# Sum of squares of the RMSNorms moved into the loops that produce their inputs

## The chip, the cores and the metric

The kernel runs as one program on the 8 NeuronCores of one Trainium2 chip, each core with its own two prompt streams and two running streams; the cores exchange nothing. The metric is the device time of the slowest core, in microseconds (us).

## The reference

One inference step of a two-layer streaming encoder with model width 1024. Layer 0 is a Mamba-2 (SSD) mixer and a SwiGLU FFN, layer 1 is banded attention and a SwiGLU FFN; a shared K/V is made between them. Every sub-layer stands between two RMSNorms, and this is what the change is about:

```python
def rmsnorm(x, w):
    xf = x.astype(jnp.float32)
    y = xf * lax.rsqrt(jnp.mean(xf * xf, axis=-1, keepdims=True) + EPS)
    return (y * w.astype(jnp.float32)).astype(x.dtype)
...
        if layer < N_A:
            mp, ... = ssd_mixer(rmsnorm(xp, nw[0]), ...)
        else:
            kp, vp = shared_kv(xp, kv_norm_w, w_kv)      # rmsnorm(x, kv_norm_w) @ w_kv
            qp = rmsnorm(xp, nw[0]) @ attn_w_q[i]
            mp = prompt_band_attention(qp, kp, vp, ...) @ attn_w_o[i]
        xp = xp + rmsnorm(mp, nw[1])
        xp = xp + rmsnorm(swiglu(rmsnorm(xp, nw[2]), ffn_w_in[layer], ffn_w_out[layer]), nw[3])
```

The same is done for the running streams (xs). Prompt: 16 streams of 2048 frames; running: 16 streams of 64 frames.

## The kernel before

**Tiles and stages.** A core works through ten tiles one after the other: four tiles of 512 frames for each of its two prompt streams, then two tiles of 64 frames (T = 512 or 64). Activations lie transposed, 1024 features as 8 chunks of 128 partitions by T columns: `xT` is the residual stream in f32, `mT` the output of a sub-layer in f32, `ub` and `u2` normed inputs in bf16, `ynorm` (16 chunks) the gated SSD output, `OT` (the same memory) the attention output, `hid` (22 chunks) the FFN's hidden layer. A tile goes through load (transposes), norm0, dt, four groups of input projection, SSD blocks and gated norm, outproj, post0, ffn0, kvq (K, V and Q projections), attn, oproj, its residual update, ffn1 and store. Weights come as slabs from a bf16 copy in DRAM into four rotating buffers, two slabs ahead of use; in the first tile GpSimd's DMA queue writes this copy as it goes (`cast_slab`).

**Order.** Each engine runs its instructions in the order in which the Python code adds them (`Sched.add`); semaphores wait on the last writer and the readers of each 64-byte stretch of SBUF, of each PSUM bank as a whole. An instruction that waits holds up all that follow on its engine. PSUM banks for results come in rotation from `nps()`, banks 0 to 5 (0 to 3 during attention, which accumulates in 4 to 7).

**The output projections.** outproj makes mT chunk by chunk: 8 chunks with 16 matmuls of 128x512 each, then a copy from PSUM to mT, on ACT for even chunks and on DVE for odd ones. The FFN's second half is the same with 22 matmuls per chunk, oproj with 8. The matmuls of the next chunk stand right behind those of the last one.

**norm_r (L552).** For each of n chunks a square from f32 into one of two bf16 buffers `sq`, on ACT, POOL and DVE in turn, and a matmul with an all-ones matrix that adds it up over partitions in one bank. Then ACT takes Ln and Exp to get the inverse root `rA` in all partitions. It is called 12 times per tile: norm0 over xT, four gated norms over 4 chunks, three norms over xT (before ffn0, kvq, ffn1) and four over mT (in `post_residual`, L784).

**post_residual** runs norm_r over mT and then, for each of 8 chunks, a scalar_tensor_tensor on DVE into the single buffer `tmpn` (line L400) and a tensor_tensor add into xT (L396), the add on POOL for even chunks and on DVE for odd ones.

Matmuls of every kind carry line L380, transposes L384, ACT's activations L392, two-input operations L396, copies L415 (ACT) and L416, DMAs L375: these are lines of helpers.

Of the kernel before, what the change touches and what calls it, by code (L numbers as in the profile page):

```python
# [10 lines left out]
AF = mybir.ActivationFunctionType  # L11

D = 1024
# [9 lines left out]
EPS = 1e-6  # L23
# [21 lines left out]
class Sched:  # L45
# [37 lines left out]
    def add(self, eng, fn, reads=(), writes=(), dma=False):  # L83
        op = Op(eng, fn, dma)
        op.idx = len(self.ops[eng])
        op.phase = self.phase
        rk = []
        for r in reads:
            rk.extend(self.keys(r))
        wk = []  # L90
        for w in writes:
            wk.extend(self.keys(w))
        deps = []
        for k in rk:
            w = self.lastw.get(k)
            if w is not None:
                deps.append(w)
        for k in wk:
            w = self.lastw.get(k)
            if w is not None:  # L100
                deps.append(w)
            deps.extend(self.readers.get(k, ()))
        need = {}
        for d in deps:
            if d.dma:
                key = (d.eng, d.dsem)
                if self.dwaited[eng].get(key, 0) < d.dval:
                    self.dwaited[eng][key] = d.dval
                    op.dwaits.append((d.eng, d.dsem, d.dval))
            else:  # L110
                if d.eng == eng and eng == "pe":
                    continue
                if need.get(d.eng, -1) < d.idx:
                    need[d.eng] = d.idx
        for e2, idx in need.items():
            if self.waited[eng][e2] < idx:
                self.waited[eng][e2] = idx
                p = self.ops[e2][idx]
                p.needs_inc = True
                op.waits.append(p)  # L120
        if dma:
            n = self.dcount[eng]
            self.dcount[eng] = n + 1
            op.dsem = n % self.NDSEM
            op.dval = 16 * (n // self.NDSEM + 1)
            if n >= self.NDSEM:
                key = (eng, op.dsem)
                if self.dwaited[eng].get(key, 0) < op.dval - 16:
                    self.dwaited[eng][key] = op.dval - 16
                    op.dwaits.append((eng, op.dsem, op.dval - 16))  # L130
        for k in rk:
            self.readers.setdefault(k, []).append(op)
        for k in wk:
            self.lastw[k] = op
            self.readers[k] = []
        self.ops[eng].append(op)
        return op
# [46 lines left out]
def build(n_ptiles=4, with_sample=True, dbg=None, upto='all', upto_s=None):  # L184
# [80 lines left out]
    ps = [est.enter_context(nc.psum_tensor("psb%d" % i, [128, 512], F32)) for i in range(8)]  # L265
# [6 lines left out]
    def nps():  # L272
        b_ = ps[prot[0] % rot[0]]
        prot[0] += 1
        return b_

    xT = alloc([8, 512], F32)
# [18 lines left out]
    rA = alloc([512], F32)  # L296
# [4 lines left out]
    class Ar:  # L301
        def __init__(self, start):
            self.p = start
# [75 lines left out]
    def mm(out, lhsT, rhs, start=True, stop=True):  # L379
        return S.add("pe", lambda e: e.matmul(out, lhsT=lhsT, rhs=rhs, start=start, stop=stop),  # L380
                     reads=[lhsT, rhs], writes=[out])
# [4 lines left out]
    def act(out, in_, func, bias=0.0, scale=1.0):  # L386
        rd = [in_]
        if not isinstance(bias, float):
            rd.append(bias)
        if not isinstance(scale, float):  # L390
            rd.append(scale)
        return S.add("act", lambda e: e.activation(out=out, in_=in_, func=func, bias=bias, scale=scale),  # L392
                     reads=rd, writes=[out])

    def tt(eng, out, in0, in1, op):
        return S.add(eng, lambda e: e.tensor_tensor(out=out, in0=in0, in1=in1, op=op), reads=[in0, in1], writes=[out])  # L396
# [16 lines left out]
    def cp(eng, out, in_):  # L413
        if eng == "act":
            return S.add("act", lambda e: e.copy(out=out, in_=in_), reads=[in_], writes=[out])  # L415
        return S.add(eng, lambda e: e.tensor_copy(out=out, in_=in_), reads=[in_], writes=[out])  # L416
# [132 lines left out]

    per_tile.extend(tile_weight_list())  # L550

    def norm_r(chunks, T, Dn, rt):  # L552
        pb_ = nps()
        n = len(chunks)
        for i, c in enumerate(chunks):
            s_ = sq[i % 2]
            e = ("act", "pool", "dve")[i % 3]
            if e == "act":
                act(s_[:, 0:T], c, AF.Square)
            else:  # L560
                tt(e, s_[:, 0:T], c, c, ALU.mult)
            mm(pb_[:, 0:T], onesB[:], s_[:, 0:T], start=(i == 0), stop=(i == n - 1))
        act(lnt[:, 0:T], pb_[:, 0:T], AF.Ln, bias=EPS, scale=1.0 / Dn)
        act(rt[:, 0:T], lnt[:, 0:T], AF.Exp, scale=-0.5)

    upto_g = upto
    xloaded = [False]
# [8 lines left out]
    def run_tile(kind, b, ti, wbase, nxt=None):  # L576
# [204 lines left out]
                cp(("act", "dve")[c4 % 2], stst[:, c4 * 4:(c4 + 1) * 4, :], pb_[:, :].rearrange("p (c n) -> p c n", c=4))  # L781
            dma("sp", (ssmp_d if kind == "p" else ssms_d)[b].rearrange("(c p) n -> p c n", p=128), stst[:])

        def post_residual(lyr, j):  # L784
            norm_r([mT[:, c, 0:T] for c in range(8)], T, D, rA)
            for c in range(8):
                e_ = ew2()
                stt(e_, tmpn[:, 0:T], mT[:, c, 0:T], ncol(lyr, j, c), rA[:, 0:T], ALU.mult, ALU.mult)
                tt(e_, xT[:, c, 0:T], xT[:, c, 0:T], tmpn[:, 0:T], ALU.add)

        S.phase = 'outproj'
        for mg in range(4):
            w_ = nslab()
            for mi in range(2):
                m = mg * 2 + mi
                pb_ = nps()
                for kc in range(16):
                    mm(pb_[:, 0:T], w_[:, kc, mi * 128:(mi + 1) * 128], ynorm[:, kc, 0:T], start=(kc == 0), stop=(kc == 15))
                cp(("act", "dve")[m % 2], mT[:, m, 0:T], pb_[:, 0:T])
        if upto == 'outproj_nores':  # L800
            return len(per_tile) + wbase
        S.phase = 'post0'
        post_residual(0, 1)
        if upto == 'outproj':
            return len(per_tile) + wbase

        def ffn(lyr):
            norm_r([xT[:, c, 0:T] for c in range(8)], T, D, rA)
            for c in range(8):
                stt(ew2(), ub[:, c, 0:T], xT[:, c, 0:T], ncol(lyr, 2, c), rA[:, 0:T], ALU.mult, ALU.mult)  # L810
            for j in range(6):
                wg = nslab()
                wu = nslab()
                for mi in range(4 if j < 5 else 2):
                    m = j * 4 + mi
                    pg = nps()
                    for kc in range(8):
                        mm(pg[:, 0:T], wg[:, kc, mi * 128:(mi + 1) * 128], ub[:, kc, 0:T], start=(kc == 0), stop=(kc == 7))
                    pu = nps()
                    for kc in range(8):  # L820
                        mm(pu[:, 0:T], wu[:, kc, mi * 128:(mi + 1) * 128], ub[:, kc, 0:T], start=(kc == 0), stop=(kc == 7))
                    s_ = sg[m % 2]
                    act(s_[:, 0:T], pg[:, 0:T], AF.Silu)
                    tt("dve", hid[:, m, 0:T], s_[:, 0:T], pu[:, 0:T], ALU.mult)
            for mg in range(4):
                wA = nslab()
                wB = nslab()
                for mi in range(2):
                    m = mg * 2 + mi
                    pb_ = nps()  # L830
                    for kc in range(22):
                        w_ = wA[:, kc, mi * 128:(mi + 1) * 128] if kc < 11 else wB[:, kc - 11, mi * 128:(mi + 1) * 128]
                        mm(pb_[:, 0:T], w_, hid[:, kc, 0:T], start=(kc == 0), stop=(kc == 21))
                    cp(("act", "dve")[m % 2], mT[:, m, 0:T], pb_[:, 0:T])
            post_residual(lyr, 3)

        if upto == 'mixer':
            return len(per_tile) + wbase
        S.phase = 'ffn0'
        ffn(0)  # L840
        if upto == 'ffn0':
            return len(per_tile) + wbase
        dump("x1", xT[:, :, 0:T], (b * n_ptiles + ti) if kind == "p" else None)
# [1 line left out]
        S.phase = 'kvq'  # L845
        cur = (ti % 2) if kind == "p" else 0
        prv = 1 - cur
        norm_r([xT[:, c, 0:T] for c in range(8)], T, D, rA)
        for c in range(8):
            stt(ew2(), u2[:, c, 0:T], xT[:, c, 0:T], pcol[:, PC_KVN + c:PC_KVN + c + 1], rA[:, 0:T], ALU.mult, ALU.mult)  # L850
            stt(ew2(), ub[:, c, 0:T], xT[:, c, 0:T], ncol(1, 0, c), rA[:, 0:T], ALU.mult, ALU.mult)
# [130 lines left out]
        if upto == 'attn':  # L982
            return len(per_tile) + wbase
        S.phase = 'oproj'
        for m2 in range(2):
            w_ = nslab()
            for mi in range(4):
                m = m2 * 4 + mi
                pb_ = nps()
                for kc in range(8):  # L990
                    mm(pb_[:, 0:T], w_[:, kc, mi * 128:(mi + 1) * 128], OT[:, kc, 0:T], start=(kc == 0), stop=(kc == 7))
                cp(("act", "dve")[m % 2], mT[:, m, 0:T], pb_[:, 0:T])
        if nxt is not None and upto == 'all':
            load_x(*nxt)
        post_residual(1, 1)
        S.phase = 'ffn1'
        ffn(1)
        S.phase = 'store'
        for nb in range(NB):
            for c2 in range(2):  # L1000
# [98 lines left out]
```

How the kernel before makes its waits and increments, by code:

```python
                def body(h):  # L156
                    for op in self.ops[e]:
                        for p in op.waits:
                            h.wait_ge(esem[p.eng], p.semval)
                        for (qe, s, v) in op.dwaits:
                            h.wait_ge(dsem[qe][s], v)
                        ins = op.fn(h)
                        if op.dma:
                            ins.then_inc(dsem[e][op.dsem], 16)
                        elif op.needs_inc:
                            ins.then_inc(esem[e], 1)
                    if e in dsem:
                        n = self.dcount[e]
                        for s in range(len(dsem[e])):
                            cnt = (n - s + self.NDSEM - 1) // self.NDSEM
                            if cnt > 0:
                                h.wait_ge(dsem[e][s], 16 * cnt)
```

## Time and profile before

| | us |
|---|---|
| median of 4 runs | 8382.11 |
| the four runs | 8767.69, 8643.66, 8115.52, 8120.56 |
| profiled execution, device time | 8109.06 |
| its span, slowest core (core 0) | 8107.5 |
| spans of the 8 cores | 8068.8 to 8107.5 |
| TensorE busy in matmuls | 5215.7 (64%) |
| DVE busy | 3309.9 (41%) |
| ACT busy | 2343.1 (29%) |
| POOL busy | 1395.9 (17%) |
| granted TensorE clock, mean | 0.77 of 2.4 GHz |

The busy shares are means over stages with different limits. The granted clock is 1.0 (2.4 GHz) or 0.5 (1.2 GHz) at any moment.

### The profile page before, as it was taken

How to read it: one execution, taken by the hardware profiler on the slowest of the kernel's cores; microseconds unless marked ns; L12 is line 12 of the kernel's file. 1: busy time of each engine (PE TensorE's matmuls, PEld its weight loads, DVE VectorE, ACT ScalarE, POOL GpSimd, SP SyncE). 2: the span in 40 equal slices, each digit the busy share in tenths (PEclk: the TensorE clock that was granted, in tenths of full speed). 3: DMA queues.
4: the chain of work that ended last, by engine and by line, in shares of the span. 5: the costliest groups of instructions: out<-in, count | busy, mean ns of one | idle time of the engine just before them, and what ended most of it. 6: DMA issues, size and time to landing. Idle time of an engine off the chain costs nothing.

```text
span 8107.5 us, 89018 instructions; the slowest of 8 cores (8068.8 to 8107.5 us)
## 1 busy us (share of the span) xinstructions
PE 5215.7 (64%) x26147; PEld 2394.8 (30%) x26570; DVE 3309.9 (41%) x5154; ACT 2343.1 (29%) x5004; POOL 1395.9 (17%) x1519
## 2 busy tenths in 40 slices
PE   1567755886477846885587647774687558854535
PEld 0232322333232323332232323232233223323324
DVE  1534354244525354335525452535343552522222
ACT  1422143133413242223312341324231431312222
POOL 1320133002400031002200240013100330000000
PEclk8677876887688867886787768886788668875555
DMA  6779711312031302221131203130222112124435
GB/s 118 104 134 160 146 62 37 117 58 84 29 107 52 107 27 76 104 86 55 50 107 68 84 29 107 52 107 27 73 81 91 55 50 97 74 97 149 162 97 197
DMA packets 229383, 712.56 MB, mean 88 GB/s; under 512 B 45380, under 2 KB 129076, under 8 KB 177716
## 3 DMA queue, kind: packets, MB, share of 16 engines
q1 hardware_dynamic: 146916, 649.10, 23.3%
q0 software_dynamic: 82000, 57.74, 6.4%
q8 instruction: 231, 3.78, 0.2%
q14 instruction: 236, 1.93, 0.1%
HBM read 730.31 MB, written 96.16 MB: 102 GB/s over the span
## 4 chain that ended last, share of the span: by engine, by line
PE 50%; DVE 18%; issue 9%; ACT 8%; POOL 7%; DMA 7%; DVEq 0%; SPq 0%; another core or an unknown queue 0%; ACTq 0%; POOLq 0%
PE psb L380 47%; DVE t L400 10%; POOL t L396 7%; ACT t L392 7%; DVE t L396 6%; PE psb L384 3%; DMA t<-wscr 3%; DMA t<-sconv 2%; DVE t L975 1%; DVE t L976 1%; ACT L392 1%; DMA t<-relb 1%; DVEq L159 0%; DVE t L416 0%; DMA wscr<-win 0%
## 5 line engine op out<-in xcount | busy, mean ns | idle before, releaser
L380 PE MATMUL psb<-t,t 128*128 128x512 bf16 (+8 forms) x24665 | 4939.0, 350 | 2380.6 <-ACT t L392 1263.8
L380 PEld LDWEIGHTS psb<-t,t 128*128 128x128 bf16 (+3 forms) x25088 | 2162.1, 108 | 5154.2 <-issue 3485.3
L392 ACT ACTIVATE t<-psb 128x512 f32<-128x512 f32 (+10 forms) x2576 | 1122.2, 450 | 1951.5 <-PE psb L380 1740.1
L400 DVE SCALAR_TENSOR_TENSOR t<-t,t,t 128x512 f32<-128x512 f32 (+3 forms) x1600 | 1014.2, 666 | 1200.6 <-ACT t L392 869.9
L396 POOL TENSOR_TENSOR t<-t,t 128x512 bf16<-128x512 f32 (+4 forms) x768 | 918.3, 1209 | 1647.3 <-DVE t L396 559.5
L396 POOL TENSOR_TENSOR t<-t 128x512 bf16<-128x512 f32 (+1 forms) x280 | 263.7, 942 | 4105.3 <-DVE t L416 2894.5
L396 DVE TENSOR_TENSOR t<-t,psb 128x512 bf16<-128x512 f32 (+2 forms) x696 | 426.0, 627 | 1124.9 <-PE psb L380 1054.7
L396 DVE TENSOR_TENSOR t<-t,t 128x8 f32<-128x8 f32 (+4 forms) x776 | 501.6, 650 | 647.3 <-ACT t L392 630.3
L392 ACT ACTIVATE t<-t 128x512 f32<-128x512 f32 (+5 forms) x701 | 383.5, 547 | 1239.6 <-PE psb L380 754.0
L415 ACT COPY t<-psb 128x512 f32<-128x512 f32 (+1 forms) x494 | 256.1, 519 | 1586.6 <-PE psb L380 1028.9
L384 PE MATMUL psb<-t,t 128*128 128x128 f32 (+2 forms) x1482 | 342.9, 384 | 506.2 <-ACT t L415 221.1
L416 DVE COPY t<-psb 128x512 f32<-128x512 f32 (+4 forms) x383 | 202.5, 536 | 1109.4 <-PE psb L380 1017.9
L384 PEld LDWEIGHTS psb<-t,t 128*128 128x128 f32 (+2 forms) x1482 | 246.7, 193 | 553.2 <-issue 549.7
L396 DVE TENSOR_TENSOR t<-psb,t 128x512 bf16<-128x512 f32 (+5 forms) x602 | 312.2, 543 | 57.6 <-PE psb L384 21.8
L975 DVE RECIPROCAL t<-psb 64x512 f32<-64x512 f32 (+1 forms) x80 | 224.0, 2801 | 197.6 <-PE psb L380 196.1
L392 ACT ACTIVATE t<-t,t 128x128 bf16<-128x128 f32 (+1 forms) x544 | 171.7, 386 | 343.7 <-DVE t L396 343.7
L416 POOL COPY t<-t 128x3 f32<-128x3 f32 x288 | 125.4, 447 | 669.4 <-ACT t L415 368.7
L392 ACT ACT_TABLE_LOAD x121 | 155.2, 1283 | 256.6 <-PE psb L380 229.0
L976 DVE RECIPROCAL t<-psb 64x512 f32<-64x512 f32 (+1 forms) x80 | 223.2, 2790 | 8.3
L396 DVE TENSOR_TENSOR t<-t 128x512 bf16<-128x512 f32 (+1 forms) x200 | 187.1, 935 | 85.2 <-PE psb L380 77.9
L415 ACT CAST t<-psb 128x128 bf16<-128x128 f32 (+4 forms) x232 | 79.0, 342 | 331.1 <-PE psb L380 234.6
L392 ACT ACTIVATE t<-psb,t 128x512 f32<-128x512 f32 (+1 forms) x240 | 170.3, 710 | 0.1
(24 smaller groups left out, 414.0 us busy)
## 6 DMA issues: line engine op xcount, KB each, us to landing
t<-wscr SPq DMA_DIRECT2D x400, 1024.0 KB
t<-wscr SPq DMA_DIRECT2D x160, 704.0 KB
t<-wscr SPq DMA_DIRECT2D x80, 512.0 KB
wscr<-fin POOLq DMA_DIRECT2D x20, 1024.0 KB, 38.9
t<-xp SPq DMA_DIRECT2D x8, 2048.0 KB
yp<-t SPq DMA_DIRECT2D x8, 2048.0 KB
wscr<-fout POOLq DMA_DIRECT2D x16, 704.0 KB, 70.6
wscr<-win POOLq DMA_DIRECT2D x8, 1024.0 KB, 72.2
```

The costliest lines, as they stand in the source:

```text
L380: return S.add("pe", lambda e: e.matmul(out, lhsT=lhsT, rhs=rhs, start=start, stop=stop), reads=[lhsT, rhs], writes=[out])
L384: return S.add("pe", lambda e: e.transpose(out, in_, identF[0:n, 0:n]), reads=[in_, identF[:]], writes=[out])
L392: return S.add("act", lambda e: e.activation(out=out, in_=in_, func=func, bias=bias, scale=scale), reads=rd, writes=[out])
L396: return S.add(eng, lambda e: e.tensor_tensor(out=out, in0=in0, in1=in1, op=op), reads=[in0, in1], writes=[out])
L400: return S.add(eng, lambda e: e.scalar_tensor_tensor(out=out, in0=in0, scalar=scalar, in1=in1, op0=op0, op1=op1), reads=[in0, scalar, in1] ...
L415: return S.add("act", lambda e: e.copy(out=out, in_=in_), reads=[in_], writes=[out])
L416: return S.add(eng, lambda e: e.tensor_copy(out=out, in_=in_), reads=[in_], writes=[out])
L975: S.add("dve", lambda e, a0=a0: e.reciprocal(out=rden[64:128, 0:T], in_=a0[64:128, 0:T]), reads=[a0[64:128, 0:T]], writes=[rden[64:128, 0:T]])
L976: S.add("dve", lambda e, a1=a1: e.reciprocal(out=rden[0:64, 0:T], in_=a1[0:64, 0:T]), reads=[a1[0:64, 0:T]], writes=[rden[0:64, 0:T]])
```

## The change

`norm_r` is cut into a class `NormAcc` with three steps: the constructor takes one of PSUM banks 6 and 7 in turn, `add(c)` issues the square and the ones-matmul of one chunk, `finish` issues Ln and Exp. The engine of the square and the sq buffer go on rotating over all norms of the program instead of starting anew at each. norm0 and the gated norms still add all their chunks in one place. For the four norms over mT, `add` follows each chunk's copy in the loop of the output projection; for the three norms over xT behind a residual update, `add` follows each chunk's add in `post_residual`.

```diff
--- before.py
+++ after.py
@@ -549,19 +549,39 @@
 
     per_tile.extend(tile_weight_list())
 
-    def norm_r(chunks, T, Dn, rt):
-        pb_ = nps()
-        n = len(chunks)
-        for i, c in enumerate(chunks):
-            s_ = sq[i % 2]
-            e = ("act", "pool", "dve")[i % 3]
+    nstat = [0, 0]
+
+    class NormAcc:
+        def __init__(self, n, T):
+            self.bank = ps[6 + nstat[0] % 2]
+            nstat[0] += 1
+            self.i = 0
+            self.n = n
+            self.T = T
+
+        def add(self, c):
+            T = self.T
+            s_ = sq[nstat[1] % 2]
+            e = ("act", "pool", "dve")[nstat[1] % 3]
+            nstat[1] += 1
             if e == "act":
                 act(s_[:, 0:T], c, AF.Square)
             else:
                 tt(e, s_[:, 0:T], c, c, ALU.mult)
-            mm(pb_[:, 0:T], onesB[:], s_[:, 0:T], start=(i == 0), stop=(i == n - 1))
-        act(lnt[:, 0:T], pb_[:, 0:T], AF.Ln, bias=EPS, scale=1.0 / Dn)
-        act(rt[:, 0:T], lnt[:, 0:T], AF.Exp, scale=-0.5)
+            mm(self.bank[:, 0:T], onesB[:], s_[:, 0:T], start=(self.i == 0), stop=(self.i == self.n - 1))
+            self.i += 1
+
+        def finish(self, Dn, rt):
+            T = self.T
+            assert self.i == self.n
+            act(lnt[:, 0:T], self.bank[:, 0:T], AF.Ln, bias=EPS, scale=1.0 / Dn)
+            act(rt[:, 0:T], lnt[:, 0:T], AF.Exp, scale=-0.5)
+
+    def norm_r(chunks, T, Dn, rt):
+        a_ = NormAcc(len(chunks), T)
+        for c in chunks:
+            a_.add(c)
+        a_.finish(Dn, rt)
 
     upto_g = upto
     xloaded = [False]
@@ -781,14 +801,17 @@
                 cp(("act", "dve")[c4 % 2], stst[:, c4 * 4:(c4 + 1) * 4, :], pb_[:, :].rearrange("p (c n) -> p c n", c=4))
             dma("sp", (ssmp_d if kind == "p" else ssms_d)[b].rearrange("(c p) n -> p c n", p=128), stst[:])
 
-        def post_residual(lyr, j):
-            norm_r([mT[:, c, 0:T] for c in range(8)], T, D, rA)
+        def post_residual(lyr, j, acc_in, nxt_acc=None):
+            acc_in.finish(D, rA)
             for c in range(8):
                 e_ = ew2()
                 stt(e_, tmpn[:, 0:T], mT[:, c, 0:T], ncol(lyr, j, c), rA[:, 0:T], ALU.mult, ALU.mult)
                 tt(e_, xT[:, c, 0:T], xT[:, c, 0:T], tmpn[:, 0:T], ALU.add)
+                if nxt_acc is not None:
+                    nxt_acc.add(xT[:, c, 0:T])
 
         S.phase = 'outproj'
+        acc_o = NormAcc(8, T)
         for mg in range(4):
             w_ = nslab()
             for mi in range(2):
@@ -797,15 +820,18 @@
                 for kc in range(16):
                     mm(pb_[:, 0:T], w_[:, kc, mi * 128:(mi + 1) * 128], ynorm[:, kc, 0:T], start=(kc == 0), stop=(kc == 15))
                 cp(("act", "dve")[m % 2], mT[:, m, 0:T], pb_[:, 0:T])
+                acc_o.add(mT[:, m, 0:T])
         if upto == 'outproj_nores':
             return len(per_tile) + wbase
         S.phase = 'post0'
-        post_residual(0, 1)
+        acc_f0 = NormAcc(8, T)
+        post_residual(0, 1, acc_o, acc_f0)
         if upto == 'outproj':
             return len(per_tile) + wbase
 
-        def ffn(lyr):
-            norm_r([xT[:, c, 0:T] for c in range(8)], T, D, rA)
+        def ffn(lyr, acc_pre, nxt_acc):
+            acc_pre.finish(D, rA)
+            acc_m = NormAcc(8, T)
             for c in range(8):
                 stt(ew2(), ub[:, c, 0:T], xT[:, c, 0:T], ncol(lyr, 2, c), rA[:, 0:T], ALU.mult, ALU.mult)
             for j in range(6):
@@ -832,12 +858,14 @@
                         w_ = wA[:, kc, mi * 128:(mi + 1) * 128] if kc < 11 else wB[:, kc - 11, mi * 128:(mi + 1) * 128]
                         mm(pb_[:, 0:T], w_, hid[:, kc, 0:T], start=(kc == 0), stop=(kc == 21))
                     cp(("act", "dve")[m % 2], mT[:, m, 0:T], pb_[:, 0:T])
-            post_residual(lyr, 3)
+                    acc_m.add(mT[:, m, 0:T])
+            post_residual(lyr, 3, acc_m, nxt_acc)
 
         if upto == 'mixer':
             return len(per_tile) + wbase
         S.phase = 'ffn0'
-        ffn(0)
+        acc_kv = NormAcc(8, T)
+        ffn(0, acc_f0, acc_kv)
         if upto == 'ffn0':
             return len(per_tile) + wbase
         dump("x1", xT[:, :, 0:T], (b * n_ptiles + ti) if kind == "p" else None)
@@ -845,7 +873,7 @@
         S.phase = 'kvq'
         cur = (ti % 2) if kind == "p" else 0
         prv = 1 - cur
-        norm_r([xT[:, c, 0:T] for c in range(8)], T, D, rA)
+        acc_kv.finish(D, rA)
         for c in range(8):
             stt(ew2(), u2[:, c, 0:T], xT[:, c, 0:T], pcol[:, PC_KVN + c:PC_KVN + c + 1], rA[:, 0:T], ALU.mult, ALU.mult)
             stt(ew2(), ub[:, c, 0:T], xT[:, c, 0:T], ncol(1, 0, c), rA[:, 0:T], ALU.mult, ALU.mult)
@@ -982,6 +1010,7 @@
         if upto == 'attn':
             return len(per_tile) + wbase
         S.phase = 'oproj'
+        acc_a = NormAcc(8, T)
         for m2 in range(2):
             w_ = nslab()
             for mi in range(4):
@@ -990,11 +1019,13 @@
                 for kc in range(8):
                     mm(pb_[:, 0:T], w_[:, kc, mi * 128:(mi + 1) * 128], OT[:, kc, 0:T], start=(kc == 0), stop=(kc == 7))
                 cp(("act", "dve")[m % 2], mT[:, m, 0:T], pb_[:, 0:T])
+                acc_a.add(mT[:, m, 0:T])
         if nxt is not None and upto == 'all':
             load_x(*nxt)
-        post_residual(1, 1)
+        acc_f1 = NormAcc(8, T)
+        post_residual(1, 1, acc_a, acc_f1)
         S.phase = 'ffn1'
-        ffn(1)
+        ffn(1, acc_f1, None)
         S.phase = 'store'
         for nb in range(NB):
             for c2 in range(2):
```

## Rows read from the trace of the kernel before

**Rows 1.** The page: the span, and the chain that ended last, by engine

```profile
span 8107.5 us, 89018 instructions; the slowest of 8 cores (8068.8 to 8107.5 us)
...
PE 50%; DVE 18%; issue 9%; ACT 8%; POOL 7%; DMA 7%; DVEq 0%; SPq 0%; another core or an unknown queue 0%; ACTq 0%; POOLq 0%
```

**Rows 2.** Waits of TensorE: us in total, times, longest us

```profile
PE psb L380 <- ACT t L392: 1263.8, 412, 10.4
PE psb L380 <- POOL t L396: 514.8, 252, 11.8
```

**Rows 3.** Windows, fourth tile: us; busy (count) of PE, PEld, DVE, ACT, POOL; clock; DMA

```profile
3121.00:3149.00 28.00, 27.67 (x127) 12.68 (x129) 4.56 (x7) 4.04 (x7) 1.04 (x1) 0.99 0.64 225
...
3263.00:3301.00 38.00, 37.79 (x173) 17.07 (x175) 2.78 (x5) 2.87 (x5) 1.04 (x1) 1.00 0.53 176
...
3491.00:3498.00 7.00, 6.21 (x17) 2.44 (x19) 0.96 (x2) 0.59 (x1) 1.04 (x1) 0.56 0.00 0
```

**Rows 4.** Timeline, end of outproj, fourth tile: start us, us, engine, operation

```profile
3145.84 0.59 ACT L415 COPY t<-psb 128x512 f32<-128x512 f32 x1 [6.32 <-PE psb L380]
...
3149.37 0.69 DVE L416 COPY t<-psb 128x512 f32<-128x512 f32 x1 [6.28 <-PE psb L380]
...
3149.98 0.68 DVE L396 TENSOR_TENSOR t<-t 128x512 bf16<-128x512 f32 x1
...
3151.33 1.04 POOL L396 TENSOR_TENSOR t<-t 128x512 bf16<-128x512 f32 x1 [20.75 <-PE psb L380]
...
3152.52 1.13 PE L380 MATMUL psb<-t,t 128*128 128x512 bf16 x2 [1.12 <-POOL t L396]
...
3153.20 0.63 ACT L392 ACTIVATE t<-t 128x512 bf16<-128x512 f32 x1 [2.85 <-PE psb L380]
...
3154.98 0.58 PE L380 MATMUL psb<-t,t 128*128 128x512 bf16 x1 [0.42 <-POOL t L396]
3155.66 0.60 ACT L392 ACTIVATE t<-psb 128x512 f32<-128x512 f32 x1 [1.83 <-PE psb L380]
```

**Rows 5.** Timeline, residual update behind it and the next norm

```profile
3157.15 0.75 DVE L400 SCALAR_TENSOR_TENSOR t<-t,t,t 128x512 f32<-128x512 f32 x1 [4.23 <-ACT t L392]
3158.05 1.26 POOL L396 TENSOR_TENSOR t<-t,t 128x512 f32<-128x512 f32 x1 [3.21 <-DVE t L400]
...
3171.00 1.04 POOL L396 TENSOR_TENSOR t<-t 128x512 bf16<-128x512 f32 x1
3171.15 1.44 DVE L400 SCALAR_TENSOR_TENSOR t<-t,t,t 128x512 f32<-128x512 f32 x1 [1.51 <-POOL t L396]
...
3172.69 0.69 DVE L396 TENSOR_TENSOR t<-t,t 128x512 f32<-128x512 f32 x1
...
3179.25 0.60 ACT L392 ACTIVATE t<-psb 128x512 f32<-128x512 f32 x1 [1.89 <-PE psb L380]
```

**Rows 6.** Timeline: one ones-matmul at the full clock, fourth tile

```profile
3303.91 0.38 PE L380 MATMUL psb<-t,t 128*128 128x512 bf16 x1 [1.12 <-POOL t L396]
```

**Rows 7.** Timeline of TensorE, FFN output of the first tile

```profile
611.53 30.34 PE L380 MATMUL psb<-t,t 128*128 128x512 bf16 x129 [3.50 <-DMA t<-wscr]
643.77 2.53 PE L380 MATMUL psb<-t,t 128*128 128x512 bf16 x11 [1.91 <-DMA t<-wscr]
656.42 9.79 PE L380 MATMUL psb<-t,t 128*128 128x512 bf16 x34 [10.12 <-DMA t<-wscr]
```

**Rows 8.** Windows: behind the wait of 1.91 us, and an SSD stretch

```profile
643.70:650.00 6.30, 2.53 (x11) 1.00 (x11) 0.00 (x0) 0.00 (x0) 0.00 (x0) 1.00 1.00 107
...
3020.00:3031.00 11.00, 6.11 (x44) 3.65 (x45) 6.33 (x16) 4.07 (x11) 5.35 (x5) 0.50 0.00 0
```

**Rows 9.** Timeline, oproj of the fourth tile

```profile
3491.79 15.32 PE L380 MATMUL psb<-t,t 128*128 128x512 bf16 x57 [7.09 <-DVE t L396]
```

**Rows 10.** Timeline, outproj of the first 64-token tile: last copy, and Ln

```profile
7420.83 0.22 DVE L416 COPY t<-psb 128x64 f32<-128x64 f32 x1 [2.91 <-PE psb L380]
...
7423.41 0.23 ACT L392 ACTIVATE t<-psb 128x64 f32<-128x64 f32 x1 [0.67 <-PE psb L380]
```

## The prediction

> **What bounds the kernel now.** I began with the page. The chain that ended last puts half of the span on TensorE and shares the rest among DVE, ACT, POOL and DMA [rows 1]: the reader is to see that no engine is the bound throughout, and that TensorE sets the time where its matmuls run back to back. The list of who waited for whom names the squares' engines, ACT and POOL, as what TensorE waits for longest [rows 2]; much of the ACT sum lies in the SSD stage, which the change leaves alone, so the list does not say what a norm costs. For that I went to the stretches of one steady tile. While the output projections run, 127 matmuls fill 28 us and 173 fill 38 us, one per 0.220 us, at a granted clock of 0.99 and 1.00 [rows 3]. In these stretches DVE, ACT and POOL are nearly idle, which is the cover that the change wants to use; but TensorE has no idle time there to give. Last I read the timeline behind the projection: the norm's tail [rows 4] and the residual update with the norm after it [rows 5].
>
> **The four norms over mT (outproj, FFN output twice, oproj).** Before, the eight squares come after all eight chunks. The last chunk's copy starts at 3149.37 and Ln starts at 3155.66 [rows 4]: 6.29 us of tail, with TensorE mostly waiting. The change puts each chunk's square and its ones-matmul behind the chunk's copy, and so puts the ones-matmul into TensorE's program order ahead of the next chunk's matmuls. That matmul waits for the square, the square for the copy, the copy for the chunk's own last matmul. What is queued behind it on TensorE is the whole next chunk: 16, 22 or 8 matmuls with nothing missing but their turn. All later work waits for these.
>
> The hold, step by step, from [rows 4]. A matmul lasts 0.38 us where the clock is full [rows 6] (0.58 at the lower level, as in the tail) against a slot of 0.22, so 0.16 us of draining, and 0.10 until the copy starts (3154.98 + 0.58 to 3155.66): 0.26. The copy takes 0.59 on ACT or 0.69 on DVE, mean 0.64. Handing over between engines takes 0.15 (POOL ends 3152.37, TensorE starts 3152.52; DVE to POOL at 3157.90 to 3158.05 is the same [rows 5]). The square takes 0.63 on ACT, 0.68 on DVE, 1.04 on POOL, mean 0.78, and another 0.15 leads to TensorE. Together 0.26 + 0.64 + 0.15 + 0.78 + 0.15 = 1.98 us idle (1.83 to 2.24 by engine), and 0.22 for the ones-matmul, which before ran in the tail: 2.20 us per chunk. Seven chunks delay a successor: 15.4 us. The eighth makes the new tail, from its copy to Ln: 0.64 + 0.15 + 0.78 + 0.15 + 0.38 + 0.10 = 2.20. So 15.4 + 2.2 - 6.3 = +11.3 us per norm, +45.2 for the four of a tile.
>
> **The clock.** The holds also break a stretch that ran at 2.4 GHz. Two rows bound the price. After a wait of 1.91 us between dense matmuls the granted clock was still 1.00 [rows 7, 8]. After 3.50 us of waiting, 129 matmuls took 30.34 us where 0.220 each gives 28.4 [rows 7]: one fall costs 1.9 us. A hold of 1.83 to 1.98 us (ACT, DVE squares) is nearest to the first row: 0. One of 2.24 us (POOL square) lies between; I take half of the falls, 8/3 x 0.5 x 1.9 = 2.5 us for each of the three norms with 16 or 22 matmuls per chunk, 7.5 together. Bounds: 0, and 1.9 for all eight, 45.6. Oproj has only 8 matmuls per chunk, 1.8 us of work for 2.0 of hold, and starts at the lower level (0.56, [rows 3]; 57 matmuls in 15.32 us where 0.22 each gives 12.5, [rows 9]). The SSD stage, 6.11 us busy in 11, ran at 0.50 [rows 8]. At 1.2 GHz throughout, its 64 matmuls cost 64 x 0.22 = 14.1 more, of which 2.8 are paid already: 0 to 11.3; I take 4.
>
> The Trainium skill, TensorE: Matmul & The Clock Gate, holds both views. "Loop structure matters more than you think" says that short evictions between groups leave the clock alone; "A second HAM failure mode: psum-queue depth-cycling" describes small idles between matmul groups that make it swing between the levels. By the first the clock term is 0, by the second it goes toward its upper bound; the row with 1.91 us speaks for the first, and no row has a train of such gaps.
>
> **The three norms over xT fed from the residual (after post0, ffn0, post1).** Before, the last residual add ends at 3173.38 and Ln starts at 3179.25: 5.87 us [rows 5]. After, only the last square and matmul are left: 0.15 + 0.78 + 0.15 + 0.58 + 0.10 = 1.76, a gain of 4.1. But the update is itself a serial chain of DVE and POOL through the one buffer tmpn, and the squares join its queues: behind each DVE square waits the next scalar_tensor_tensor (0.68 + 0.1 each), and a POOL square stretches the DVE instruction beside it from 0.75 to 1.44 [rows 5], 0.69 each. Eight thirds of each give 2.1 + 1.8 = 3.9, less the one stretch that before already has: 3.2. ACT's squares have ACT idle beside them: 0. Net -0.9 each, -2.6 per tile (between -12 if no square is felt, and +2 if a POOL square costs its whole 1.04 and two handovers).
>
> **Parts with no price.** The two fixed banks leave nps() its six; attention uses all eight, but it runs after the K/V norm's Ln has read its bank and before oproj's accumulator starts. The rotation of square engines no longer restarts: in norm0 and the four gated norms a POOL square comes last one time in three, some tenths more, and first at another, as much less. No DMA is moved on SP. On POOL the weight casts of the first tile now stand among squares; at 1.04 us a square that is nothing beside their queue.
>
> **First and last tiles.** In the first tile the FFN output waits for weights anyway (3.50, 1.91 and 10.12 us, [rows 7]): 15 us of hold are covered. In the two 64-token tiles the tail is 2.58 us [rows 10] and becomes about 1.1; a hold is about 0.96 with its slot. Exposed, a norm gains 7 x 0.96 + 1.1 - 2.6 = +5.2, +42 for eight; hidden behind slab waits, -1.5 each, -12. Most of these stretches wait for slabs: I take +15.
>
> **Sum.** A tile: 45.2 + 7.5 + 4 - 2.6 = 54.1; eight: 433; with -15 and +15: 433. The profiled execution took 8109 us (span 8107.5 and 1.6 around it), so 8542 us, 5.3% more. Two of the four runs shown agree with it (8116 and 8121); the other two lie at 8644 and 8768, which puts the median at 8382. The forecast is for executions like the profiled one.
>
> **Rivals.** (a) The clock never falls for such gaps: 8 x (45.2 - 2.6) = 341, 8450 us. For it the 1.91 us row; against it that the holds come eight in a row and POOL's are longer. (b) The clock falls at nearly every hold and oproj stays at 1.2 GHz: 8 x (45.2 + 45.6 + 11.3 - 2.6) = 796, 8905 us. For it the SSD stretch; against it that chunks of 16 and 22 matmuls are 3.5 to 4.8 us of dense work between holds. (c) Not slower: the hold is covered, because TensorE would have waited for its weight slab there anyway, and the shortened tails remain. The place is the output projections; the gain is 4 x 4.1 + 2.6 = 19 us a tile, 152 in all, 7957 us. The point from which it decides: a chunk's delay below (6.29 - 2.20 + 0.65) / 7 = 0.68 us, slot included, where I count 2.20. Against it: matmuls one per 0.22 us with no wait in [rows 3]; such waits exist only in the first tile and the short tiles. (d) The change is neutral: the ones-matmuls cost what the tails gave, because the squares run earlier than I read (the copy and square both short), about 8110 to 8270. It needs a hold under about 1 us, half of the shortest sum of rows.
>
> **How the numbers follow.** My forecast 0.65, with its own range 8480 to 8640; (a) 0.15; (b) 0.10, with half of it below 8800 for a partial loss; (c) 0.04; (d) 0.06. The range must leave out no more than 0.2: 8400 to 8800 takes in the forecast, (a) and the milder half of (b). Two per cent, about what a measurement of this kernel can tell from no change, are 7947 to 8271: faster 0.03, within 0.07 ((d) and most of (c)), slower 0.90.
>
> **What would show it.** In the profile after: TensorE's stretches in the output projections break up into groups of 17, 23 or 9 matmuls with about 2 us between them, released by ACT, DVE and POOL squares in turn; outproj grows from 28 to about 46 us; Ln starts some 2.2 us after the last copy; the update's DVE chain is longer, with its Ln 1.8 us behind the last add; the granted clock falls somewhat in oproj and least in the FFN output. The prediction would be wrong if TensorE started the next chunk's matmuls ahead of the waiting ones-matmul, if groups were closer than 1 us, or if the clock sat at 0.5 throughout the projections.

## The result and the profile after

The changed kernel is slower: the ratio of its time to that of the kernel before is 1.0484, 95% interval 1.0465 to 1.0504. Some executions of either kernel have one die or both at a lower granted clock and are longer: the medians of all executions contain them (8382 for the four of before, 8494 for ten), the ratio and the times given below leave them out (before 8116 to 8143 us, after 8516 to 8522), and of a profiled execution with such a die the other die is read. Everything of after is from core 0 on die 0, beside core 0 of before (span 8107.5, [rows 1]): +396 us. By the medians of the dies it is 8511 beside 8096 to 8099, +412 to +416.

The list of cores of the changed kernel: span and mean granted clock.

```profile
core 0: 8503.7 us, clock 0.777
...
die 0 (median of its cores): 8511.3 us, clock 0.777
die 1 (median of its cores): 8709.7 us, clock 0.749
```

The waits of TensorE on that core, beside [rows 2]: ACT 1263.8 became 1315.5, POOL 514.8 became 547.9, and DVE at L396 (squares among other operations), 201.5 before, became 495.0. The ACT and POOL sums hide as much as they show: their waits in the old tails are gone, and new ones in the projections have come in their place.

```profile
PE psb L380 <- ACT t L392: 1315.5, 454, 10.6
PE psb L380 <- POOL t L396: 547.9, 295, 9.3
PE psb L380 <- DVE t L396: 495.0, 314, 8.8
```

TensorE's timeline in outproj of the fourth tile, the stretch of [rows 3]: start, us, and in brackets the idle time before with what ended it.

```profile
3264.63 3.40 PE L380 MATMUL psb<-t,t 128*128 128x512 bf16 x15
3269.57 3.83 PE L380 MATMUL psb<-t,t 128*128 128x512 bf16 x17 [1.54 <-ACT t L392]
3275.59 3.83 PE L380 MATMUL psb<-t,t 128*128 128x512 bf16 x17 [2.19 <-POOL t L396]
3281.25 3.61 PE L380 MATMUL psb<-t,t 128*128 128x512 bf16 x16 [1.83 <-DVE t L396]
3286.59 3.83 PE L380 MATMUL psb<-t,t 128*128 128x512 bf16 x17 [1.72 <-ACT t L392]
...
3303.61 3.83 PE L380 MATMUL psb<-t,t 128*128 128x512 bf16 x17 [1.60 <-ACT t L392]
```

Before, 127 matmuls stood here in one group. Now they stand in groups of 17, the ones-matmul first and sixteen behind it (where a row has 16, one record is missing: the weight loads beside it are 17), with 1.5 to 2.2 us between, ended by ACT, POOL and DVE in turn. From 3269.57 to 3303.61 six chunks take 34.04 us, 5.67 each; 17 slots of 0.22 are 3.74, so each hold costs 1.93 us.

One hold on all engines, and the new tail:

```profile
3273.51 0.69 DVE L416 COPY t<-psb 128x512 f32<-128x512 f32 x1 [6.30 <-PE psb L380]
3274.40 1.04 POOL L396 TENSOR_TENSOR t<-t 128x512 bf16<-128x512 f32 x1 [14.13 <-DVE t L416]
...
3307.54 0.69 DVE L416 COPY t<-psb 128x512 f32<-128x512 f32 x1 [9.51 <-PE psb L380]
3308.44 1.04 POOL L396 TENSOR_TENSOR t<-t 128x512 bf16<-128x512 f32 x1 [16.04 <-DVE t L416]
3309.62 0.38 PE L380 MATMUL psb<-t,t 128*128 128x512 bf16 x1 [2.19 <-POOL t L396]
3310.10 0.60 ACT L392 ACTIVATE t<-psb 128x512 f32<-128x512 f32 x1 [6.63 <-PE psb L380]
```

Copy, then square, then the matmul at 3275.59: the three engines take turns, and none works beside another. The last copy to Ln is 3307.54 to 3310.10, 2.56 us where [rows 4] had 6.29. The shortened tail is there, and it was bought with seven holds.

The residual update and the norm behind it, to be held against [rows 5]:

```profile
3313.84 0.69 DVE L396 TENSOR_TENSOR t<-t 128x512 bf16<-128x512 f32 x1 [1.51 <-POOL t L396]
3314.45 0.75 DVE L400 SCALAR_TENSOR_TENSOR t<-t,t,t 128x512 f32<-128x512 f32 x1
...
3318.35 0.75 DVE L400 SCALAR_TENSOR_TENSOR t<-t,t,t 128x512 f32<-128x512 f32 x1 [1.51 <-POOL t L396]
3318.46 1.55 POOL L396 TENSOR_TENSOR t<-t 128x512 bf16<-128x512 f32 x1 [0.20 <-POOL t L396]
3319.21 1.34 DVE L396 TENSOR_TENSOR t<-t,t 128x512 f32<-128x512 f32 x1
...
3329.87 0.69 DVE L396 TENSOR_TENSOR t<-t,t 128x512 f32<-128x512 f32 x1
...
3332.28 0.60 ACT L392 ACTIVATE t<-psb 128x512 f32<-128x512 f32 x1 [0.88 <-PE psb L380]
```

Last add to Ln: 3330.56 to 3332.28, 1.7 us instead of 5.9. But the DVE square at 3313.84 pushes the next scalar_tensor_tensor back by 0.6, and a POOL square and a DVE add side by side take 1.55 and 1.34 instead of 1.04 and 0.69. From the first Ln to the second it was 3155.66 to 3179.25, 23.6 us; it is now 3310.10 to 3332.28, 22.2.

Last, windows of after (columns as in [rows 3]) for the clock, all of the fourth tile: outproj; oproj; the first part of ffn0's output; a later piece of it. Below them stands TensorE in that piece and in oproj.

```profile
3264.00:3313.00 49.00, 30.73 (x138) 13.29 (x139) 8.00 (x12) 6.62 (x11) 3.64 (x4) 0.99 0.47 150
...
3650.00:3700.00 50.00, 22.21 (x70) 7.46 (x70) 15.42 (x15) 5.46 (x9) 4.89 (x4) 0.77 0.12 38
3422.00:3443.00 21.00, 15.34 (x68) 6.54 (x69) 2.08 (x3) 1.22 (x2) 1.12 (x2) 1.00 0.39 104
3464.00:3473.00 9.00, 7.09 (x24) 2.71 (x24) 1.39 (x2) 0.00 (x0) 0.00 (x0) 0.81 0.46 129
```

```profile
3456.85 5.12 PE L380 MATMUL psb<-t,t 128*128 128x512 bf16 x22 [1.72 <-ACT t L392]
3464.10 6.81 PE L380 MATMUL psb<-t,t 128*128 128x512 bf16 x23 [2.12 <-POOL t L396]
...
3665.47 2.10 PE L380 MATMUL psb<-t,t 128*128 128x512 bf16 x9 [1.72 <-ACT t L392]
3669.70 3.52 PE L380 MATMUL psb<-t,t 128*128 128x512 bf16 x9 [2.13 <-POOL t L396]
3675.03 2.10 PE L380 MATMUL psb<-t,t 128*128 128x512 bf16 x9 [1.81 <-DVE t L396]
...
3683.02 1.06 PE L380 MATMUL psb<-t,t 128*128 128x512 bf16 x4 [2.19 <-POOL t L396]
3684.29 1.91 PE L380 MATMUL psb<-t,t 128*128 128x512 bf16 x4 [0.22 <-issue]
3687.82 3.51 PE L380 MATMUL psb<-t,t 128*128 128x512 bf16 x9 [1.62 <-DVE t L396]
```

In outproj the clock held (0.99). Behind a hold that ended with a POOL square, 23 matmuls once took 6.81 us where 22 took 5.12: one fall, 1.7 us. In oproj 9 matmuls take 2.10 us at the full clock, and 3.52 behind the first POOL hold. Behind the second POOL hold the clock fell within the group (4 in 1.06, then 4 in 1.91), and it was still down behind the DVE hold that followed (3.51). The mean is 0.77.

Counted over all eight 512-frame tiles of core 0, of holds that began at 2.4 GHz: in outproj and the two FFN outputs the clock fell in the group behind 14 of 55 POOL holds and 1 of 113 ACT and DVE holds (one that had grown to 2.01 us); in oproj behind all 13 POOL holds and none of 15 ACT and DVE holds.

**Where the 396 us are.** Stage lengths read in the timeline: a projection from its first copy into mT to Ln (outproj of the fourth tile: 3125.11 to 3155.66 before, 3268.12 to 3310.10 after), an xT norm with its update from that Ln to the next stage's first scalar_tensor_tensor. Means over the eight 512-frame tiles; for ffn0's output without the first tile, where it was 55.0 before and 55.2 after. All are read on core 0, e1 and e2 on a core of die 1; the last row differs by up to 17 us between the cores of one execution.

| stage, us | before | after | e1 | e2 | e3 | e4 | e5 | e6 |
|---|---|---|---|---|---|---|---|---|
| outproj to Ln | 30.5 | 43.1 | 31.0 | 42.9 | 27.9 | 40.2 | 50.3 | 27.8 |
| ffn0 output to Ln | 40.6 | 53.3 | 41.2 | 53.0 | 38.2 | 50.4 | 58.2 | 38.2 |
| oproj to Ln | 19.9 | 36.0 | 20.6 | 36.0 | 18.0 | 30.1 | 41.2 | 18.1 |
| ffn1 output to Ln | 40.6 | 53.4 | 41.3 | 52.9 | 38.2 | 50.4 | 58.5 | 38.1 |
| residual update and xT norm (three) | 25.1 | 23.6 | 23.6 | 25.5 | 23.6 | 23.6 | 23.7 | 20.1 |
| two 64-token tiles, together | 913 | 917 | 912 | 927 | 898 | 920 | 926 | 892 |

The four projections together: 8 x (12.6 + 12.8 + 16.1) + 7 x 12.7 = +421; the xT norms: 24 x 1.5 = -36; the 64-token tiles +4; what is left, +7, is mostly the stretch from norm0 to outproj.

Two of these numbers hold for core 0 and not for its neighbours. The first tile's ffn0 output took 42 to 57 us on the cores of before and 54 to 56 on die 0 of after: cores 1 and 3 lost 12 to 13 us there, core 0 nothing. And the stretch from the last 512-frame Ln to the end, most of it the 64-token tiles, took 931 us in the mean of the eight cores of before and 946 on die 0 of after, +15, where core 0 has +4. The 512-frame stages of the other seven tiles agree within 1 us between the cores.

### The profile page after: what moved, and what is told of

The parts are those of the page before. It is cut to its first block, busy times and chain, and to the rows that moved or that the text cites. A ratio compares the mean times of both kernels' runs of the same rounds, so it can differ in the third digit from the quotient of the medians.

```text
span 8733.9 us, 88527 instructions; the slowest of 8 cores (8501.2 to 8733.9 us)
## 1 busy us (share of the span) xinstructions
PE 5522.5 (63%) x26147; PEld 2446.7 (28%) x26570; DVE 3310.3 (38%) x5220; ACT 2318.2 (27%) x4951; POOL 1405.8 (16%) x1506
## 4 chain that ended last, share of the span: by engine, by line
PE 49%; DVE 18%; ACT 9%; issue 9%; POOL 7%; DMA 6%; another core or an unknown queue 1%; DVEq 0%; ACTq 0%; SPq 0%; POOLq 0%
PE psb L380 47%; DVE t L400 9%; POOL t L396 7%; ACT t L392 7%; DVE t L396 6%; PE psb L384 3%; DMA t<-wscr 2%; DMA t<-sconv 2%; DVE t L416 1%; ACT t L415 1%; DVE t L1003 1%; DVE t L1004 1%; ACT L392 1%; DMA t<-relb 1%
## 5 line engine op out<-in xcount | busy, mean ns | idle before, releaser
L380 PE MATMUL psb<-t,t 128*128 128x512 bf16 (+8 forms) x24665 | 5244.9, 365 | 2713.6 <-ACT t L392 1311.5
L380 PEld LDWEIGHTS psb<-t,t 128*128 128x128 bf16 (+3 forms) x25088 | 2211.3, 110 | 5745.2 <-issue 4511.3
L396 POOL TENSOR_TENSOR t<-t,t 128x512 bf16<-128x512 f32 (+4 forms) x768 | 917.7, 1208 | 1784.1 <-DVE t L400 650.4
L396 POOL TENSOR_TENSOR t<-t 128x512 bf16<-128x512 f32 (+1 forms) x267 | 275.1, 1030 | 4640.3 <-ACT t L415 2595.8
L396 DVE TENSOR_TENSOR t<-t,psb 128x512 bf16<-128x512 f32 (+2 forms) x696 | 425.5, 627 | 1185.2 <-PE psb L380 1115.1
L396 DVE TENSOR_TENSOR t<-t,t 128x8 f32<-128x8 f32 (+4 forms) x776 | 519.2, 672 | 646.8 <-ACT t L392 629.8
L392 ACT ACTIVATE t<-t 128x512 f32<-128x512 f32 (+5 forms) x648 | 354.1, 546 | 1246.5 <-DVE t L396 383.0
L384 PE MATMUL psb<-t,t 128*128 128x128 f32 (+2 forms) x1482 | 346.4, 387 | 492.8 <-ACT t L415 210.7
L396 DVE TENSOR_TENSOR t<-t 128x512 bf16<-128x512 f32 (+1 forms) x266 | 189.0, 710 | 420.7 <-ACT t L415 291.0
L396 DVE TENSOR_TENSOR t<-psb,t 128x512 bf16<-128x512 f32 (+5 forms) x602 | 312.1, 543 | 55.2 <-PE psb L384 22.5
```

The lines of the kernel that those rows point to most:

```text
L384: return S.add("pe", lambda e: e.transpose(out, in_, identF[0:n, 0:n]), reads=[in_, identF[:]], writes=[out])
```

## The experiments

A die in brackets says whose cores' median span is meant. Theory A is mine: the waiting ones-matmul stands ahead of the next chunk's matmuls in TensorE's order. B: the spread squares slow the producers' engines. C: it is the clock, not the waiting.

**e1, only the xT norms streamed.** The `add` calls leave the projection loops:

```diff
         def post_residual(lyr, j, acc_in, nxt_acc=None):
+            for c in range(8):
+                acc_in.add(mT[:, c, 0:T])
             acc_in.finish(D, rA)
...
-                acc_o.add(mT[:, m, 0:T])
-                    acc_m.add(mT[:, m, 0:T])
-                acc_a.add(mT[:, m, 0:T])
```

> Streaming only for the three norms over xT; the four norms over mT add all their chunks after the projection again. Theory A (the waiting ones-matmul stands ahead of the next chunk's matmuls on TensorE and holds them, in the projections only): the whole loss goes, and the xT part's gain is left, about 1.5 us for each of 24 norms, 36 us: ratio to before 0.995 (0.992 to 0.998), some 8080 us. Theory B (squares spread among the producers slow the producers' own engines, wherever they are put): the residual update with its chain over DVE and POOL is the place where this bites most, so a loss of 1 to 2 per cent stays.

Measured: 8100.0 us (die 1) against 8098.7 before, a ratio of 1.000; over all executions on record, dies at the full clock have medians of 8083 to 8100 here and 8091 to 8112 before, some 13 us less in the mean (0.998, the edge of the expected range). The loss of 400 us is gone, against B. The expected 0.995 was missed: of its 36 us a third is left. The xT norms gave their 1.5 us each (36), but each mT norm became 0.5 to 0.7 us longer, 20 together, and the stretch from norm0 to outproj 1.1 us per tile. e9 looks at why that stretch grew; why the mT norms did was not tested.

**e2, only the mT norms streamed.** The `nxt_acc.add` calls stand in a loop of their own behind the residual update.

> Streaming only for the four norms over mT; the three norms over xT add their chunks after the residual update, as before. Theory A (the loss sits in the projections and the two parts are independent): what the xT part gave, about 38 us, is missing, so the changed kernel's 8504 to 8520 us of span become 8540 to 8560, and in each tile the stretches from Ln to the next stage's first scalar_tensor_tensor are as long as before, 25.0 us. Rival: the residual part carries some of the loss (its squares lengthen the chain over tmpn), then this kernel is not slower than the changed one.

Measured: 8567 us (die 1), 56 more than after's die 0. A little above the expected range, since the xT norms are 25.5 here and not 25.0 (24 x 1.9 = 46 more than after, and 10 in the 64-token tiles). The residual part carries none of the loss.

**e3, the ones-matmul one chunk later.** The same instructions on ACT, DVE and POOL in the same order; `add` keeps its matmul back, and `flush` issues it behind the next chunk's matmuls:

```diff
+            self.pend.append((s_, self.i))
             self.i += 1
+            if not self.late:
+                self.flush()
...
                     mm(pb_[:, 0:T], w_[:, kc, mi * 128:(mi + 1) * 128], ynorm[:, kc, 0:T], start=(kc == 0), stop=(kc == 15))
+                acc_o.flush()
                 cp(("act", "dve")[m % 2], mT[:, m, 0:T], pb_[:, 0:T])
                 acc_o.add(mT[:, m, 0:T])
```

> As the changed kernel, every copy and square in its place on the same engine, but in the projections the ones-matmul of chunk m is issued behind the matmuls of chunk m+1. Theory A: no hold is left where a chunk has 16 or 22 matmuls, some 0.2 us where it has 8; a norm over mT costs 7 x 0.22 + 2.4 in place of 6.3, so 2 to 2.5 us less than before, 70 us for 32 of them, and 36 us for the xT norms: some 8010 us, ratio 0.987 (0.980 to 0.993). Theory B: the squares stand where they stood, so the time stays near the changed kernel's, ratio 1.04 or more.

Measured: three executions of 7995 to 8001 us, a ratio between 0.982 and 0.986 to those of before, and one of 8080 (0.996 at most), whose second die has a clock of 0.762 beside 0.774 on the first. TensorE and its neighbours in outproj of the fourth tile:

```profile
3081.44 14.41 PE L380 MATMUL psb<-t,t 128*128 128x512 bf16 x65
...
3084.94 0.59 ACT L415 COPY t<-psb 128x512 f32<-128x512 f32 x1 [1.52 <-PE psb L380]
3085.61 0.63 ACT L392 ACTIVATE t<-t 128x512 bf16<-128x512 f32 x1
3088.41 0.69 DVE L416 COPY t<-psb 128x512 f32<-128x512 f32 x1 [4.27 <-PE psb L380]
3089.30 1.04 POOL L396 TENSOR_TENSOR t<-t 128x512 bf16<-128x512 f32 x1 [12.10 <-DVE t L416]
...
3096.75 14.84 PE L380 MATMUL psb<-t,t 128*128 128x512 bf16 x67 [0.90 <-DMA t<-wscr]
```

The squares stand where the changed kernel has them, and the matmuls run through beside them; the one wait left is for a weight slab. Each projection is now 1.9 to 2.6 us shorter than before instead of 12.6 to 16.1 longer. This run decides between A and B: with the squares in place, the position of one matmul per chunk is worth some 500 us, 8504 to 7993 on core 0.

**e4 and e5, the squares of the projections all on ACT, and all on POOL.** `add` gets a second argument that replaces the rotation:

```diff
-                acc_o.add(mT[:, m, 0:T])
+                acc_o.add(mT[:, m, 0:T], "act")     # e5: "pool"; the same for acc_m and acc_a
```

> As the changed kernel, but all squares of the projections are on ACT. Theory A with a small clock term: each hold takes 1.55 to 1.75 us instead of 1.86 in the mean, some 1.9 us less per norm, 60 us in all, and the falls of the clock in the projections (2 to 4 us per norm, 80 us) go: 8350 to 8410 us. Theory C (most of the loss is that the clock falls, not the waiting): more than 200 us come back, under 8280 us. Theory B: ACT is the idlest of the three here, no change beyond 20 us.

> As the changed kernel, but all squares of the projections are on POOL. Theory A: each hold takes 2.13 to 2.19 us, 0.3 more than the mean of the changed kernel, so 2.4 us more per norm, 77 us in all, and more falls of the clock, 60 to 150 us: 8650 to 8750 us, groups of 9 matmuls mostly at 1.2 GHz. Theory C: with three times as many of the holds behind which the clock fell, over 8850 us.

Measured: e4 8408 us (die 0), e5 8707 (die 0) and 8704 (die 1), both inside A's range and far from C's. TensorE in oproj of the fourth tile, of e4:

```profile
3619.57 4.00 PE L380 MATMUL psb<-t,t 128*128 128x512 bf16 x9 [8.73 <-ACT t L392]
3625.28 2.10 PE L380 MATMUL psb<-t,t 128*128 128x512 bf16 x9 [1.72 <-ACT t L392]
3628.93 2.10 PE L380 MATMUL psb<-t,t 128*128 128x512 bf16 x9 [1.54 <-ACT t L392]
3632.70 2.10 PE L380 MATMUL psb<-t,t 128*128 128x512 bf16 x9 [1.67 <-ACT t L392]
```

and of e5:

```profile
3747.21 3.42 PE L380 MATMUL psb<-t,t 128*128 128x512 bf16 x9 [2.19 <-POOL t L396]
3752.76 2.10 PE L380 MATMUL psb<-t,t 128*128 128x512 bf16 x9 [2.13 <-POOL t L396]
3757.11 3.08 PE L380 MATMUL psb<-t,t 128*128 128x512 bf16 x9 [2.25 <-POOL t L396]
3762.31 4.00 PE L380 MATMUL psb<-t,t 128*128 128x512 bf16 x9 [2.13 <-POOL t L396]
```

With ACT, once the clock is up all groups take 2.10 us; with POOL most take 3.1 to 4.0. Over the eight tiles of core 0, of holds that began at 2.4 GHz: in e4 the clock fell behind none of 210; in e5 behind 56 of 168 in the three larger projections and behind all 19 in oproj, where most of the 56 holds began at 1.2 GHz already. The two parts of the loss come apart by sum. With ACT, seven holds of 1.61 idle, 0.16 of draining and a 0.22 slot are 13.9, and a tail of about 2.1 replaces 6.3: +9.7, and the table says +9.7 and +9.8 for the projections with 16 and 22 matmuls: no clock term. With POOL, seven times 2.16 + 0.16 + 0.22 and a tail of 2.56 give +14.0, and the table says +19.8, +17.6 and +17.9 there and +21.3 in oproj: 4 to 7 us of clock.

**e6, late ones-matmuls and all squares of the residual updates on ACT.** e3, and `nxt_acc.add(xT[:, c, 0:T], "act")`.

> The late ones-matmul in the projections, and in the residual updates all squares on ACT. Theory A: the squares of the residual update lengthen its chain by what DVE and POOL spend on them, about 3.2 us a norm, and ACT has idle time there; each of 24 norms over xT gains 4.5 us against before instead of 1.5: 72 us less than with the late matmul alone, a span near 7920 us, ratio to before 0.977 (0.972 to 0.983). Rival: the chain hides the squares already and only its tail counts, then no more than 10 us are gained.

Measured: four executions of 7921 to 7938 us, a ratio between 0.973 and 0.978 to those of before: faster than both kernels. The residual update of the fourth tile:

```profile
3090.03 0.63 ACT L392 ACTIVATE t<-t 128x512 f32<-128x512 f32 x1
...
3094.73 0.63 ACT L392 ACTIVATE t<-t 128x512 bf16<-128x512 f32 x1 [1.02 <-DVE t L396]
3094.74 0.75 DVE L400 SCALAR_TENSOR_TENSOR t<-t,t,t 128x512 f32<-128x512 f32 x1
...
3106.95 0.63 ACT L392 ACTIVATE t<-t 128x512 bf16<-128x512 f32 x1 [1.02 <-DVE t L396]
...
3109.09 0.63 ACT L392 ACTIVATE t<-t 128x512 f32<-128x512 f32 x1
```

The first and last rows are the Exps of the two norms, 19.1 us apart; in the changed kernel they are 22.2 apart (3310.78 to 3332.97 in its timeline). A square and the next scalar_tensor_tensor start together, and neither is stretched.

**e7, the projections' squares on ACT as well.**

> As the kernel with late ones-matmuls and ACT squares in the residual updates, and the squares of the projections on ACT too. Theory A: they are hidden behind the next chunk's matmuls on any engine; only the last chunk's square shows, 0.63 us in place of 0.78 in the mean, and oproj's small waits behind POOL go: 5 to 15 us less, ratio within 0.002 of that kernel's.

Measured: medians of the dies 7912 and 7926 us, where e6 has 7911 and 7912. The expected 5 to 15 us less did not come. The FFN outputs are 0.2 to 0.3 us shorter on most cores and oproj 0.6 to 1.2, but outproj is 0.5 longer on cores 0 and 1 and the residual update 0.2 longer (20.3), and nothing of it is left in the span; within a measurement the two are the same.

**e9, the changed kernel with the engine chosen by the chunk's number in its norm.** `("act", "pool", "dve")[self.i % 3]`.

> The changed kernel with one edit: the engine of a square is chosen by the chunk's number within its norm, as before the change, and no longer by a counter over the whole program. Expected, if the 1 to 2 us per tile between norm0 and outproj in the changed kernel (and the others run so far) come from the rotation: that stretch as long as before, 10 us less in the eight prompt tiles, with the projections' loss as it is: a span of 8490 to 8510 us. Rival: it comes from the fixed banks 6 and 7, then that stretch stays as it is.

Measured: die medians 8498 and 8489 us against after's 8511. The stretch from norm0 to outproj, in the mean of tiles 2 to 8, is 346.4 before, 347.2 after and 345.7 here. Each kernel was read in one execution, but the cores agree: counted from norm0's Ln, the stretch is 323.2 to 323.6 us on the eight cores of before, 324.3 to 324.4 on die 0 of after and 323.0 to 323.3 on the eight cores here. So the continued rotation costs that stretch about 1 us a tile, 8 to 9 us in all, and the fixed banks nothing that shows. The projections' loss stays (+13.3, +11.9, +15.8 and +13.0 us).

## Why the prediction came out as it did

**The direction and the mechanism were right.** The hold was put at 1.98 us with draining; 1.93 was measured, with the predicted chain copy, square, ones-matmul and the groups of 17, 23 and 9. e3 shows that it is the matmul's place and not the squares. The time of 8542 us lies 0.2 to 0.3% above the executions like the profiled one (8516 to 8522), inside the prediction's own range of 8480 to 8640.

**Term by term**, predicted and measured: the mT norms with 16 or 22 matmuls per chunk +13.8 and +12.6 to 12.8; oproj +15.3 and +16.1; the first tile's cover 15, of which its ffn0 output on core 0 indeed lost only 0.2 us, though on cores 1 and 3 it lost 13 and 12; an xT norm -0.9 and -1.5; the 64-token tiles +15 and +4 (+15 in the mean of die 0); in sum 433 and 396. The mis-sized terms are the clock in the three larger projections and the DVE square in the residual update (0.78; 0.6 measured). Of the clock: half of the POOL holds were to bring a fall of 1.9 us, 2.5 per norm; a quarter did (14 of 55), at 1.7 us, which with the one behind ACT is about 1.1 per norm. In the fourth tile the hold alone gives 7 x 2.15 + 2.56 - 6.29 = 11.3, so 1.3 to 1.5 are left for it, which agrees. "Parts with no price" was not quite right: the rotation cost some 8 to 10 us, which in e1, together with the longer mT norms, ate most of the xT norms' gain.

**The step that failed** is the last one of the sum, the base. 433 us were added to the profiled execution of 8109, and 8542 was given as the time of the changed kernel, "for executions like the profiled one". But the median shown for the kernel before was 8382, and beside it 8542 is a change of +1.9%, where +4.8% was measured, 2.5 times as much. The 273 us between the two bases were named in the prediction and then put at nothing: no row and no term says why the changed kernel should stand nearer to the old median than to the old profiled execution. What the record shows in its place is that the change adds its time to like executions, 8116 to 8143 before and 8516 to 8522 after, ratio 1.0484: the added time, +433 for +396 (5.3% for 4.8%), was about right, and the absolute time could not be read against the median.

**The rivals.** (a), the clock never falls, would have been 8450: it holds for holds that ACT's squares end (e4: none of 210 brought a fall) and not for POOL's. (b), it falls nearly always, 8905: not even e5, with a POOL square in every hold, goes there, though oproj comes near it. (c), the holds are covered by waits for slabs: true in the first tile's ffn0 output alone, and there on some cores only. What (c) would have given, 7957, is what e3 nearly reaches (7995 to 8001) by removing the holds; the ones-matmuls' slots, 7 x 0.22 = 1.5 us a norm, which (c) left out, are more than the difference: 32 x 1.5 = 49, with a larger gain of the xT norms (36 us, where (c) has 21) against them. (d), neutral, needed a hold under about 1 us; 1.93 was measured.

Two passages of the Trainium skill, TensorE: Matmul & The Clock Gate, were weighed. The loop that "Loop structure matters more than you think" calls good has a copy out of PSUM between groups, which does not cost the clock, and the next matmuls follow immediately; here they wait, so it is not the same case, but where ACT's squares end the hold (1.54 to 1.88 us in e4) the clock stood as in that loop. "A second HAM failure mode: psum-queue depth-cycling" speaks of small idles between groups that make the clock swing; the holds that POOL's squares end agree with it (3.1 to 4.0 us for the same 9 matmuls).

## What to carry to other kernels

A reduction on TensorE that is fed by a copy and an elementwise step must not stand directly behind the chunk that it reduces: the engine runs in order, and every later matmul waits for the chain. Put it one chunk later, where it costs its slot alone; here that turned +4.8% into -1.6%. And when work is moved into a serial chain of two engines, give it to the third: with ACT squares the same residual update went from 23.6 to 20.1 us.

## What the runs showed of the hardware

The clock reacted to holds that differ by half a microsecond. In oproj, with 9 matmuls between, holds of 1.54 to 1.81 us left it at 2.4 GHz, and behind nearly every hold of 2.1 us or more that began at 2.4 GHz it fell to 1.2 GHz in the next 9 matmuls (13 of 13 on core 0 of the changed kernel, 53 of 55 on the four cores of its die 0, 19 of 19 on core 0 of e5). In the larger projections, with 17 or 23, such holds brought a fall in 14 of 55 cases and, in e5, 56 of 168, and holds under 1.9 us in none (of 109, and of 168 in e4). So an elementwise step that is 0.4 us longer cost up to 1.9 us more in the matmuls behind it (4.00 instead of 2.10 in e5). Whether the idle time or the number of matmuls between decides, no run here tells apart.

Operations of DVE with two inputs and a POOL square beside them hardly overlapped: from 3318.35 to 3320.55 a scalar_tensor_tensor, a POOL square and an add took 2.20 us, where their durations without company (0.75, 1.04, 0.69) add up to 2.48. The Trainium skill, SBUF — State Buffer, "SBUF: two separate sides", describes a port pair for which a DVE operation with two SBUF inputs and a GpSimd operation that reads SBUF exclude each other for a whole instruction; these rows agree but for the 0.28 us by which they are shorter than one after the other.
